# Encoder layer on 8 cores: the opening of the first FFN reordered

### What is the reference?

```python
def encoder_layer(x, c, ...):
    mod = jax.nn.silu(c) @ w_ada + b_ada                               # (B, 9D)
    sh1, sc1, gt1, sh2, sc2, gt2, sh3, sc3, gt3 = jnp.split(mod, N_MOD, axis=-1)
    h = modulate(rmsnorm(x, g_ffn1), sh1, sc1)      # h * (1 + scale) + shift
    x = x + 0.5 * gt1[:, None, :] * swiglu(h, w_ffn1_in, w_ffn1_out)   # (silu(a) * b) @ w_out
    # mixing sub-layer (attention and short conv), then a second half-step FFN
    ...
```

### What does the change do?

SyncE loads the bias and the gains of the modulation ahead of the first x block, and the modulation waits for these two alone. GpSimd issues three w1i tiles between the second and the third quarter of w_ada, and no longer waits for x block 1 before the next ones; x block 2 waits for w1i 6 instead of w1i 4. Three tiles instead of two go through the matmuls by quarters. The Silu table is loaded by a one-column Silu right after the first statistics. The first block then takes tiles 3, 4 and 5 with the second block's preparation between them; tile 6 of the first block goes between tiles 5 and 6 of the second, whose first tile runs its a and b halves row by row of H (`by_k`). In the second block the third block's squares are put at the fourth and fifth of eight tiles, its statistics after the sixth, its modulations at the seventh and eighth. The diff, cut to its core:

```diff
+FIRST_A, FIRST_B = (0, 1, 6), (2, 3, 7)
...
-    def ffn_in(name, j, tb):
+    def ffn_in(name, j, tb, banks=None, by_k=False):
         n = cnt["ffn"]
         cnt["ffn"] += 1
-        ba, bb = n % 2, 2 + n % 2
-        add("ffn", name=name, j=j, tb=tb, n=n, free_a=list(emptied[ba]), free_b=list(emptied[bb]))
+        ba, bb = banks or (n % 2, 2 + n % 2)
+        add("ffn", name=name, j=j, tb=tb, n=n, ba=ba, bb=bb, by_k=by_k, free_a=list(emptied[ba]), free_b=list(emptied[bb]))
         emptied[ba] = [("act", ("silu", n))]
...
     add("in_c")
-    for q in range(4):
+    add("in_mod")
+    for q in (0, 1):
         add("ada_in", q=q)
-        if q == 1:
-            ring.pump(2)
+    ring.pump(3)
     add("in_x", tb=0)
     add("in_const")
-    ring.pump(3)
-    add("in_x", tb=1)
     add("consts")
+    for q in (2, 3):
+        add("ada_in", q=q)
     ring.pump()
-    for tb in (2, 3, 4):
+    for tb in (1, 2, 3, 4):
         add("in_x", tb=tb)
     add("csb")
-    cnt["stat"] = 3
+    cnt["stat"] = 1
     for i in range(8):
         n_sq(0, 0, i)
     n_stats(0, 0)
-    cnt["stat"] = 1
+    add("silu_table")
     def ada_slice(q):
-        bank = (4, 5, 6, 4)[q]
-        add("ada_slice", q=q, bank=bank, free=list(emptied[bank]))
-        emptied[bank] = [("dve", ("ada_slice", q))]
-
-    def first_mm(q):
-        for k in (2 * q, 2 * q + 1):
-            add("first", i=k)
-
-    ada_slice(0)
-    n_mod(0, 0, 0)
-    n_mod(0, 0, 1)
-    for q in range(1, 4):
-        ada_slice(q)
-        first_mm(q - 1)
+        add("ada_slice", q=q, bank=4, free=list(emptied[4]))
+        emptied[4] = [("dve", ("ada_slice", q))]
         n_mod(0, 0, 2 * q)
         n_mod(0, 0, 2 * q + 1)
-    first_mm(3)
+
+    def first_mm(k):
+        add("first", i=k)
+
+    ada_slice(0)
+    ada_slice(1)
+    for k in range(4):
+        first_mm(k)
+    for q in (2, 3):
+        ada_slice(q)
+        first_mm(2 * q)
+        first_mm(2 * q + 1)
     add("first_out")
-    for j in range(2):
+    for j in range(3):
         gates[("w1i", j, 0)] = j
-        emptied[j] = [("act", ("silu", j))]
-        emptied[2 + j] = [("dve", ("gate", j))]
-    cnt["ffn"] = 2
+        emptied[FIRST_A[j]] = [("act", ("silu", j))]
+        emptied[FIRST_B[j]] = [("dve", ("gate", j))]
+    cnt["ffn"] = 3
     add("ones")
-    many = lambda what, lo, hi: [(what, k) for k in range(lo, hi)]
-    pre = [[[], [], many("sq", 0, 8), [], many("mod", 0, 2), many("mod", 2, 5), many("mod", 5, 8), []],
-           [many("sq", 0, 4), many("sq", 4, 8), [], many("mod", 0, 3), many("mod", 3, 6), many("mod", 6, 8), [], []]]
-
-    def ahead(tb, j):
-        for what, i in pre[tb > 0][j]:
-            if what == "sq":
-                n_sq(0, tb + 1, i, "dve" if tb == 0 and i % 2 == 1 else "act")
-            else:
-                n_mod(0, tb + 1, i)
-
     add("lfc_in", s=0, hf=0)
     add("lfc_in", s=0, hf=1)
+
+    cnt["stat"] = 2
+    ffn_in("w1i", 3, 0, banks=(4, 5))
+    for i in range(8):
+        n_sq(0, 1, i, "dve" if i % 2 == 1 else "act")
+    ffn_in("w1i", 4, 0)
+    n_stats(0, 1, on_vec=True)
+    for i in range(3):
+        n_mod(0, 1, i)
+    ffn_in("w1i", 5, 0)
+    for i in range(3, 8):
+        n_mod(0, 1, i)
+
+    many = lambda what, lo, hi: [(what, k) for k in range(lo, hi)]
+    pre = {1: [[], [], [], many("sq", 0, 4), many("sq", 4, 8), [], many("mod", 0, 4), many("mod", 4, 8)]}
+    pre[2] = pre[3] = [many("sq", 0, 4), many("sq", 4, 8), [], many("mod", 0, 3), many("mod", 3, 6), many("mod", 6, 8),
+                       []]
+
     sums = [(0, 0), (0, 1), (1, 0), (1, 1)]
-    for tb in range(5):
-        for j in range(JB1):
+    for tb in range(1, 5):
+        order = [(j, tb) for j in range(JB1)]
+        if tb == 1:
+            order.insert(JB1 - 1, (JB1 - 1, 0))
+        for n, (j, t_) in enumerate(order):
             if tb < 4:
-                ahead(tb, j)
-            if tb > 0 or j > 1:
-                ffn_in("w1i", j, tb)
-            if tb < 4 and j == (2, 1)[tb > 0]:
-                n_stats(0, tb + 1, on_vec=tb == 0)
-            if tb < 4 and j == JB1 - 1:
-                ahead(tb, JB1)
-            if tb > 0 and j == 0:
+                for what, i in pre[tb][n]:
+                    if what == "sq":
+                        n_sq(0, tb + 1, i)
+                    else:
+                        n_mod(0, tb + 1, i)
+            ffn_in("w1i", j, t_, by_k=(j, t_) == (0, 1))
+            if tb < 4 and n == (5 if tb == 1 else 1):
+                n_stats(0, tb + 1)
+            if n == 0:
                 add("csum", s=sums[tb - 1][0], hf=sums[tb - 1][1])
...
 # tensor_program
                     ins.then_inc(*pe_done.mark(("ada", kind)))
                 elif k == "first":
                     i = t["i"]
-                    weights_ready(("w1i", 0))
-                    weights_ready(("w1i", 1))
                     pe.wait_ge(act_done, ("mod", 0, 0, i))
-                    for j in range(2):
+                    for j in range(3):
+                        weights_ready(("w1i", j))
                         v = wtile(("w1i", j))
-                        for a in range(2):
-                            ins = mm(PB[2 * a + j][:, 0:512], lhsT=v[:, a, i, :], rhs=H[:, i, 0:512],
+                        for a, banks in ((0, FIRST_A), (1, FIRST_B)):
+                            ins = mm(PB[banks[j]][:, 0:512], lhsT=v[:, a, i, :], rhs=H[:, i, 0:512],
                                      start=i == 0, stop=i == 7)
-                    ins.then_inc(*pe_done.mark(("first", i)))
+                        if i == 7:
+                            ins.then_inc(*pe_done.mark(("first", j)))
                 elif k == "ffn":
                     tb, n_ = t["tb"], t["n"]
                     t0, n = TBS[tb]
                     weights_ready((t["name"], t["j"]))
+                    v = wtile((t["name"], t["j"]))
+                    if t["by_k"]:
+                        for who, key in t["free_a"] + t["free_b"]:
+                            pe.wait_ge(done[who], key)
+                        for i in range(8):
+                            pe.wait_ge(act_done, ("mod", 0, tb, i))
+                            for a, b in ((0, t["ba"]), (1, t["bb"])):
+                                ins = mm(PB[b][:, 0:n], lhsT=v[:, a, i, :], rhs=H[:, i, t0:t0 + n],
+                                         start=i == 0, stop=i == 7)
+                                if i == 7:
+                                    ins.then_inc(*pe_done.mark(("ffab"[0:2] + "ab"[a], n_)))
+                        continue
                     h_ready(0 if t["name"] == "w1i" else 2, tb)
-                    v = wtile((t["name"], t["j"]))
-                    for a, b, free in ((0, n_ % 2, t["free_a"]), (1, 2 + n_ % 2, t["free_b"])):
+                    for a, b, free in ((0, t["ba"], t["free_a"]), (1, t["bb"], t["free_b"])):
...
 # scalar_program
                 elif k == "first_out":
-                    act.wait_ge(pe_done, ("first", 7))
-                    for j in range(2):
-                        actv(out=SAB[j][:, 0:512], in_=PB[j][:, 0:512], func=AF.Silu).then_inc(
+                    for j in range(3):
+                        act.wait_ge(pe_done, ("first", j))
+                        if j == 2:
+                            act.wait_ge(dve_done, ("gate", 0))
+                        actv(out=SAB[j % 2][:, 0:512], in_=PB[FIRST_A[j]][:, 0:512], func=AF.Silu).then_inc(
                             *act_done.mark(("silu", j)))
+                elif k == "silu_table":
+                    actv(out=SILU1[:], in_=CF[:, 0:1], func=AF.Silu).then_inc(*act_done.mark("silu_table"))
...
 # vector_program
-                    dve.wait_ge(const_in, "ada")
+                    dve.wait_ge(mod_in, "g3")
...
 # gpsimd_program
-                    pool.wait_ge(x_in[1], 0)
...
 # sync_program
                     elif tb == 2:
-                        sp.wait_ge(slot_in[4], ("w1i", 4))
+                        sp.wait_ge(slot_in[6], ("w1i", 6))
...
-                    s_.dma_start(out=BADA[:], in_=b_ada3).then_inc(*const_in.mark("bada"))
-                    s_.dma_start(out=G3[:], in_=g3).then_inc(*const_in.mark("g3"))
                     s_.dma_start(out=CW[:], in_=conv_wT).then_inc(*const_in.mark("cw"))
                     s_.dma_start(out=SCT[:], in_=scT).then_inc(*const_in.mark("sct"))
                     s_.dma_start(out=BFt[:], in_=b_f).then_inc(*const_in.mark("conv"))
-                    const_in.value["ada"] = const_in.value["conv"]
+                elif k == "in_mod":
+                    s_.dma_start(out=BADA[:], in_=b_ada3).then_inc(*mod_in.mark("bada"))
+                    s_.dma_start(out=G3[:], in_=g3).then_inc(*mod_in.mark("g3"))
                 elif k == "lfc_in":
                     s, hf = t["s"], t["hf"]
                     if s == 1:
```

More of the change, by code:

```diff
@@ L895, in build_program @@
         CF = sb("CF", [128, 24], F32)
+        SILU1 = sb("SILU1", [128, 1], F32)
         CSB = sb("CSB", [128, 24], BF16)
```

(11 more changed lines are left out.)

### Where does the old version spend its time?

The page is one execution under the profiler, slowest core; times in us unless marked ns, Lnnn a source line. Parts: engine busy times, 40 slices in busy tenths (PEclk is TensorE's granted clock), DMA queues, the critical chain, the costliest instruction groups (busy, mean ns, idle before and its releaser), DMA issues.

```text
span 1855.7 us, 35662 instructions; the slowest of 8 cores (1850.3 to 1855.7 us)
## 1 busy us (share of the span) xinstructions
PE 1785.0 (96%) x13269; PEld 953.6 (51%) x13269; DVE 753.0 (41%) x1405; ACT 760.6 (41%) x1492; POOL 240.5 (13%) x316
## 2 busy tenths in 40 slices
PE   3899999999998999999999999999999999999997
PEld 1345545555454565656565665665444444544444
DVE  1343233212367454555555455544642223322245
ACT  2563100111366666656566655665751110011132
POOL 1012000110247100000000000001520000000041
PEclk9999999999999999999999999999999999999999
DMA  9803603895227231323332222333232210422113
GB/s 174 206 5 60 108 1 47 139 167 87 69 103 170 49 85 36 84 38 83 54 81 59 69 58 62 70 118 78 83 69 35 35 29 1 80 35 35 18 46 147
DMA packets 42383, 137.92 MB, mean 74 GB/s; under 512 B 5570, under 2 KB 7972, under 8 KB 39116
## 3 DMA queue, kind: packets, MB, share of 16 engines
q0 software_dynamic: 25456, 81.03, 26.1%
q1 hardware_dynamic: 16760, 54.62, 8.3%
HBM read 180.18 MB, written 36.22 MB: 117 GB/s over the span
## 4 chain that ended last, share of the span: by engine, by line
PE 89%; DMA 4%; ACT 2%; POOL 2%; issue 1%; DVE 1%; DVEq 0%; POOLq 0%; ACTq 0%; SPq 0%
PE pb L1120 33%; PE pb L1149 21%; PE pb L1138 18%; PE pb L1190 6%; PE pb L1202 4%; PE pb L1162 3%; DMA RG<-w_ada 2%; DMA wsall<-w1i 1%; ACT H L1303 1%; PE pb L1193 1%; PE pb L1096 1%; ACT scr L1287 1%; DMA RX<-xT 1%; PE pb L1256 0%; PE pb L1223 0%
## 5 line engine op out<-in xcount | busy, mean ns | idle before, releaser
L1120 PE MATMUL pb<-H,wsall 128*128 128x512 bf16 (+1 forms) x3488 | 646.9, 348 | 9.7 <-DMA wsall<-w1i 5.4
L1149 PE MATMUL pb<-H,wsall 128*128 128x512 bf16 (+1 forms) x2240 | 491.8, 346 | 4.8 <-ACT RX L1328 4.1
L1120 PEld LDWEIGHTS pb<-H,wsall 128*128 128x128 bf16 x3488 | 312.4, 98 | 342.3 <-issue 18.4
L1386 ACT ACTIVATE RG<-pb 128x512 bf16<-128x512 f32 (+3 forms) x688 | 344.5, 532 | 170.9 <-PE pb L1193 75.7
L1138 PE MATMUL pb<-RG,wsall 128*128 128x512 bf16 (+1 forms) x2080 | 386.7, 348 | 0.3
L1316 ACT ACTIVATE tw<-pb 128x512 bf16<-128x512 f32 (+1 forms) x218 | 115.5, 531 | 618.1 <-PE pb L1120 610.3
L1473 DVE TENSOR_TENSOR RG<-pb,tw 128x512 bf16<-128x512 f32 (+1 forms) x218 | 132.8, 611 | 477.9 <-PE pb L1120 430.2
L1138 PEld LDWEIGHTS pb<-RG,wsall 128*128 128x128 bf16 x2080 | 186.6, 98 | 197.5 <-issue 3.1
L1149 PEld LDWEIGHTS pb<-H,wsall 128*128 128x128 bf16 x2240 | 193.5, 97 | 159.6 <-issue 8.9
L1190 PE MATMUL pb<-RX 68*128 68x512 bf16 (+3 forms) x640 | 214.7, 348 | 2.7 <-ACT RX L1350 2.7
L1202 PEld LDWEIGHTS pb<-RX,RG 128*128 128x128 bf16 x2176 | 138.9, 97 | 107.1 <-issue 5.9
(11 more groups left out here) (125 smaller groups left out, 977.8 us busy)
## 6 DMA issues: line engine op xcount, KB each, us to landing
wsall<-w_in POOLq DMA_DIRECT2D x32, 512.0 KB, 6.6
wsall<-w_ada POOLq DMA_DIRECT2D x28, 512.0 KB, 12.2
wsall<-w1i POOLq DMA_DIRECT2D x22, 512.0 KB, 13.2
wsall<-w2i POOLq DMA_DIRECT2D x22, 512.0 KB, 9.5
RX<-xT SPq DMA_DIRECT2D x4, 2048.0 KB, 11.2
xs<-RX SPq DMA_DIRECT2D x4, 2048.0 KB, 7.6
kT<-RX SPq DMA_DIRECT2D x32, 256.0 KB, 2.0
vo<-RX SPq DMA_DIRECT2D x32, 256.0 KB, 2.4
```

What stands on the lines that cost most here:

```text
L1120: ins = mm(PB[b][:, 0:n], lhsT=v[:, a, i, :], rhs=H[:, i, t0:t0 + n], start=i == 0, stop=i == 7)
L1149: ins = mm(PB[b][:, 0:n], lhsT=v[:, t["half"], i, :], rhs=H[:, i, t0:t0 + n], start=i == 0, stop=i == 7)
L1386: actv(out=PT[t["pt"]][:, lo:hi], in_=PB[t["bank"]][:, lo:hi], func=AF.Exp).then_inc(*act_done.mark(("exp", t["n"])))
```

### How long did it take before?

| | before |
|---|---|
| median of 3 runs | 1861.12 us (1856.25 to 1861.82) |
| the profiled execution's own time | 1857.25 us |
| its span (slowest core; all cores 1850.3 to 1855.7) | 1855.7 us |
| TensorE matmul busy | 1785.0 us (96%) |
| ScalarE busy | 760.6 us (41%) |
| VectorE busy | 753.0 us (41%) |
| GpSimd busy | 240.5 us (13%) |
| chain that ended last | PE 89%, DMA 4%, ACT 2%, POOL 2% |

### What happened to the run time?

The kernel now needs 0.63% more time.

The changed kernel takes 1870.81 us (median of 4 runs, 1869.32 to 1871.93), the kernel before, run beside it, 1859.4 us (1856.25 to 1861.82). The ratio is 1.0063, 95% interval 1.0051 to 1.0075: slower by 11.4 us.

What follows compares the result with a forecast made beforehand. It took TensorE as bound by arriving data for the first 90 us, then by its own work. A new wait of 8.3 us less 0.6 gained, about 7.7, taken as 5.9, gave 1867 us, range 1857 to 1874.

Steps and rivals of the forecast that it cites:

- X block 1 would start near 48.5 us and land near 62: Opening: w1i 2 ahead of two w_ada quarters starts x block 1 at 48.5, not 45.47 us; unblocked casts slow it.
- The second block's first tile would end near 80.5 us: Opening: after x block 1 lands, squares, statistics, Ln and Exp, modulations and Silu add about 18 us.
- The opening would gain 0.6 us: Opening: two tiles more, partly slow, end at about 89.4 us, where the old kernel stood at 90.0.
- TensorE would idle 6.3 us at the third block, as ScalarE's chain takes 13.2 us: Before the third block: two tiles, 32 matmuls or 6.9 us, must cover the 13.2 us chain after the statistics.
- The restart would lose 2 us: Behind the third-block wait: ten matmuls run slowly and lose about 2 us, as at 77.81 us.
- The sum of 7.7 us was cut to 5.9: Whole kernel: 8.3 - 0.6, about 7.7 us slower; taken as 5.9 since the third-block wait may partly hide.

### Why was the prediction right about the side, and too small?

The main cause of the loss is the place where the second block prepares the third. Statistics after the sixth of eight tiles left TensorE two tiles, 32 matmuls or 7.07 us, to cover a chain of ScalarE and VectorE of about 13.1 us (statistics end at 101.6 us, last row of H at 114.7). TensorE stood idle for 6.40 us and restarted slowly (9.90 us for 32 matmuls, 2.8 more than usual): 9.2 us. With that preparation alone put earlier the kernel took 1863.2 and 1863.5 us instead of 1870.8, and its first output projection began 8.6 us earlier; with that late preparation alone put into the kernel before, the four cores that could be compared took 9.7 us longer. So it is shown from both sides.

The forecast time came nearer than the forecast difference. The 1867 us stood on 1861.1 us for the kernel before, which beside the changed kernel took 1859.4; of the 11.4 us that were lost it foresaw 5.9. That it was no further off is in part luck.

- *X block 1 would start near 48.5 us and land near 62.* It started at 48.44 and landed at 62.46 on core 3, the core that the forecast had read, beside weight casts in flight. The Trainium skill, page "DMA: Bandwidth & Descriptors", section "Issuing engines are not separate DMA queues", says that transfers issued by different engines run on the same 16 DMA engines and interleave there. The trace agrees: 14.02 us beside the casts, 9.78 us almost alone; where the other cores show the transfer, it took 14.0 to 14.7 us and 8.7 to 10.2 us.
- *The second block's first tile would end near 80.5 us.* It ended near 81.9, on the same core.
- *The opening would gain 0.6 us.* This term failed, since it was read from one core. On core 3 it nearly held: the first output projection began 8.8 us later (226.7 to 235.5), 0.4 less than the 9.2 of the third block. But in the kernel before core 3 was the latest there; the mean of the eight cores was 224.2. Most cores had a shorter opening to lose; core 0 had restarted behind w1i 6 at 72.8 us, core 3 at 77.8. Over all cores the opening lost about 2 us. With the late preparation repaired the kernel was still 2.3 us (four cores of one chip) to 4.2 us (two launches on another) over the kernel before. Putting the third tile's weights behind w_ada again took 2.4 to 2.5 us of that away.
- *TensorE would idle 6.3 us at the third block, as ScalarE's chain takes 13.2 us.* Measured 6.40 and about 13.1. The chain could be summed from single durations of the old trace, because each engine works through its own list in order.
- *The restart would lose 2 us.* It lost 2.8 on core 3 and 1.9 to 2.9 over the eight cores. The granted clock over 114.87 to 130 us was 0.81, so part of that stretch ran at the lower of the two levels, 1.2 instead of 2.4 GHz. The 2 came from a stop of 3.92 us in the old trace, behind which 48 matmuls took 12.21 us, 1.8 more than 48 at 0.217.
- *The sum of 7.7 us was cut to 5.9, since the wait might partly hide.* This failed too. Nothing hid: between 128 and 226 us TensorE was busy for at least 97.0 of 98 us on every core of both kernels, so there was no idle time to take the loss up, and behind the first output projection no time came back either.

The restart of core 0 behind w1i 6, timeline of the kernel before, 60 to 135 us:

```profile
72.79 12.21 PE L1120 MATMUL pb<-H,wsall 128*128 128x512 bf16 x48 [2.69 <-DMA wsall<-w1i]
```

Together, as means over the eight cores: the first output projection began 11.0 us later, about 8.9 of it from the third block and some 2 from the opening, where the forecast had 8.3, less 0.6 for the opening, less a discount.

Something came behind that point too. From the first output projection to the end a core took 1628.3 us in the trace of the kernel before (mean of eight), 1630.1 in the changed kernel's, 1632.1 with the preparation put earlier and 1631.1 with two tiles besides. The traces show where: near 610 to 620 us, in the mixing sub-layer, TensorE waits for small rows that GpSimd sends to HBM and reads back (`RX<-fd`). Core 3's waits, before and after (total, times, longest):

```profile
PE pb L1223 <- DMA RX<-fd: 1.0, 1, 1.0
PE pb L1247 <- DMA RX<-fd: 2.6, 1, 2.6
```

In these four traces cores without that wait took 1627.6 to 1629.7 us for the stretch, and cores that waited 2.4 us or more 1632.9 to 1634.9. Whether the new order makes this wait longer or it differs from launch to launch stays open, as the kernel before was traced once. Core 3, the slowest in both traces, lost 8.8 us up to the first output projection and 5.1 behind it; that 9.2 and 2 come so near to the 11.4 of the slowest core is therefore in part chance.

### What carries over to other kernels?

When work for the next block is moved between the tiles of this one, count how many tiles lie between its first result and its first use, and sum the chain of the other engines from single durations, table loads and the interleaved Silu included; here two tiles (7.07 us) stood against 13.1 us. A load that is moved ahead delays all that queue behind it: here one weight tile ahead of w_ada delayed the next x block by 3 us. Compare openings over all cores, since those of one program differed by 5 us at the first output projection (221.7 to 226.7 us), and look behind the changed stretch as well: a wait for a read-back, some 400 us later, differed between cores by up to 3.5 us.

### What did the runs show of the hardware?

- The wait at the third block is the same on all cores to 0.02 us (6.38 to 6.40), although x block 1 starts at different times on them (47.30 to 48.74 us on seven of them): so it behaves as a chain of fixed durations. The slow restart behind it does not: the same wait cost 1.3 to 2.9 us there, by core, in the two kernels with the late preparation. In the kernel before, a stop of 3.80 us cost core 7 nothing and one of 3.93 us cost core 5 1.7 us (48 matmuls in 10.52 and 12.21 us, rows below).
- A table switch cost just the load. The Silu behind the fourth modulation started 1.31 us after the modulation's end (106.85 + 1.38 us to 109.54), of which the load is 1.28. The Trainium skill, page "ScalarE: Activation LUTs", section "What ACT_TABLE_LOAD costs", gives 1.28 us for the load, as here, and about 1.38 us more for a drain, 2.66 us in all. This trace shows no such addition at that switch; the measurement decides.

The restarts behind w1i 6, timelines of the kernel before, 60 to 135 us, core 7 and then core 5:

```profile
74.48 10.52 PE L1120 MATMUL pb<-H,wsall 128*128 128x512 bf16 x48 [3.80 <-DMA wsall<-w1i]
76.98 12.21 PE L1120 MATMUL pb<-H,wsall 128*128 128x512 bf16 x48 [3.93 <-DMA wsall<-w1i]
```

The stretch behind the wait, kernel after (stretch, its length, then busy time and count by engine, granted clock, DMA share, GB/s):

```profile
114.87:130.00 15.13, 15.13 (x57) 6.23 (x58) 3.40 (x5) 8.98 (x15) 3.48 (x4) 0.81 0.03 6
```

TensorE is busy for all of it, and the granted clock, 0.81, tells that it is not at full speed.
